# Projection that begins with the values, picks and last stores handed to the gates' stage, and a routing that finds four blocks of tokens itself

**Profile.** The page is one execution under the profiler, slowest core; times in us unless marked ns, Lnnn a source line. Parts: engine busy times, 40 slices in busy tenths (PEclk is TensorE's granted clock), DMA queues, the critical chain, the costliest instruction groups (busy, mean ns, idle before and its releaser), DMA issues. The chain is left out here.

```text
span 1861.8 us, 25577 instructions
## 1 busy us (share of the span) xinstructions
PE 1715.6 (92%) x8596; PEld 1421.3 (76%) x8596; DVE 1318.6 (71%) x1777; ACT 824.4 (44%) x968; POOL 413.5 (22%) x315
## 2 busy tenths in 40 slices
PE   6999989999999989999959897756999999999996
PEld 5777768787888868899958686645888888888874
DVE  4247895799991018777529943275999999999894
ACT  5355311221111225568620111234777777777773
POOL 1211230232222210000002100063333332333342
PEclk8999999999999989999959999968999999999998
DMA  4722341322222536648057423287999999999992
GB/s 158 203 102 102 136 148 47 122 100 91 102 102 91 147 101 124 146 107 180 18 206 290 180 87 124 100 307 297 380 387 381 383 372 359 374 365 379 373 374 86
DMA packets 131323, 378.39 MB, mean 203 GB/s; under 512 B 37311, under 2 KB 41407, under 8 KB 131116
## 3 DMA queue, kind: packets, MB, share of 16 engines
q1 hardware_dynamic: 113764, 350.91, 54.4%
q0 software_dynamic: 17488, 26.53, 4.0%
HBM read 336.48 MB, written 67.63 MB: 217 GB/s over the span
## 5 line engine op out<-in xcount | busy, mean ns | idle before, releaser
L1663 DVE TENSOR_TENSOR ex_wl<-ex_raw,ex_wh 128x2048 fp32r<-128x2048 f32 x191 | 435.7, 2286 | 43.5 <-ACT ex_wh L1659 43.0
L1659 ACT ACTIVATE ex_wh<-ex_raw 128x2048 fp32r<-128x2048 f32 x192 | 368.3, 1919 | 152.3 <-PE ex_upp L2218 62.5
L76 PE MATMUL sg_gp<-hT_hi,gs_wh 128*128 128x512 f32 x512 | 200.5, 392 | 3.2 <-PEq L65 3.2
L78 PE MATMUL sg_gp<-hT_hi,gs_wl 128*128 128x512 f32 x512 | 199.9, 390 | 0.0
L77 PE MATMUL sg_gp<-hT_lo,gs_wh 128*128 128x512 f32 x512 | 199.7, 390 | 0.0
L795 ACT ACTIVATE gs_wh<-gs_raw 128x1024 fp32r<-128x1024 f32 x30 | 31.8, 1061 | 263.1 <-PE sg_gp L78 263.1
L1178 DVE TENSOR_TENSOR_SCAN at_keep<-at_t 128x128 f32<-128x128 f32 (+7 forms) x32 | 43.2, 1350 | 127.9 <-POOL at_keep L1106 122.5
L740 POOL TENSOR_TENSOR gs_wl<-gs_raw,gs_wh 128x1024 fp32r<-128x1024 f32 x30 | 72.0, 2401 | 251.1 <-ACT gs_wh L795 251.1
L1274 PE MATMUL at_ops<-at_v,at_pT 128*128 128x65 f32 (+1 forms) x984 | 125.6, 270 | 0.0
L1274 PEld LDWEIGHTS at_ops<-at_v,at_pT 128*128 128x128 f32 x984 | 121.1, 193 | 0.8
L76 PEld LDWEIGHTS sg_gp<-hT_hi,gs_wh 128*128 128x128 f32 x512 | 96.5, 188 | 24.1 <-issue 4.3
(11 more groups left out here) (294 smaller groups left out, 3895.1 us busy)
## 6 DMA issues: line engine op xcount, KB each, us to landing
ex_raw<-in_w_expert_up SPq DMA_DIRECT2D x128, 1024.0 KB
ex_raw<-in_w_expert_down SPq DMA_DIRECT2D x64, 1024.0 KB
gs_raw<-in_w_gate SPq DMA_DIRECT2D x32, 512.0 KB
gatesT<-sg_go SPq DMA_DIRECT2D x32, 512.0 KB, 2.6
mg_g<-gatesT SPq DMA_DIRECT2D x8, 2048.0 KB
gs_raw<-in_w_qk SPq DMA_DIRECT2D x17, 512.0 KB
qkh<-pj_oh SPq DMA_DIRECT2D x17, 512.0 KB, 2.6
qkl<-pj_ol SPq DMA_DIRECT2D x17, 512.0 KB, 3.9
```

What stands on the lines that cost most here:

```text
L76: pe.matmul(out, a_hi, b_hi, start=(k == 0), stop=False)
L78: last = pe.matmul(out, a_lo, b_hi, start=False, stop=(k == len(lhs) - 1))
L1659: act.activation(ring.wh[r][:, :, :], ring.raw[slot][:, :, :], ACT.Copy).then_inc(ring.w_high, 1)
L1663: dve.tensor_tensor(ring.wl[r][:, :, :], ring.raw[slot][:, :, :], ring.wh[r][:, :, :].bitcast(F32), ALU.subtract).then_inc(ring.w_low, 1)
```

**Old kernel.**

| | us |
|---|---|
| median of 3 runs (lowest to highest) | 1860.86 (1859.58 to 1861.18) |
| the profiled execution, its own time | 1863.44 |
| its span in the profile | 1861.8 |
| TensorE busy | 1715.6 (92%) |
| VectorE busy | 1318.6 (71%) |
| ScalarE busy | 824.4 (44%) |
| GpSimd busy | 413.5 (22%) |

**Task.**

```python
h = rms_norm(x, norm_mix_g)
proj = h @ w_in        # q, k, v of four mixers, the indexer's q, k, w, and 4096 gate columns
...
score = einsum('bqh,bqhs->bqs', wi * IDX_HEADS ** -0.5, relu(idx_logits))   # indexer
score = where(kpos <= qpos, score, -inf)
_, idx = top_k(score, 256)                 # keys that the sparse mixer may see
...
merged = sum(sigmoid(gate_b) * (mixer_b @ w_branch[b]))
x = x + merged @ w_out
h2 = rms_norm(x, norm_ffn_g)
# router: best of 4 groups, then the best two of its 8 experts, each token
# tokens sorted by expert into blocks of 128; each block: (silu(xi @ w_g) * (xi @ w_u)) @ w_down
x = x + sum over the two experts of gate * y
```

**Change tried.** In `project` the value pieces are loaded, split and multiplied first, the value tiles as soon as their tokens are turned, with the remaining turns between their matmuls; their output goes through the two buffers that the chunks' outputs use later, and the chunks follow. VectorE picks no keys in the last chunk, and no longer after it: 16 rounds stay, and 16 go into a loop in `select_and_gate`. The stores of the last chunks are no longer waited for at the end of `project` but in `select_and_gate`, ahead of the first loads of attention heads. In `route_and_experts` the tokens of blocks 2 and 3 are found on the chip too and gathered without the table, the table's scatters are issued around these gathers, VectorE and not GpSimd splits the first weights, and the second expert's weights are loaded only after the first two gathers have landed.

```diff
+V_PIECES = 6
+GATE_PIECE = V_PIECES + QK_CHUNKS
 UNITS = [(i, h) for i in (7, 2, 6, 3, 5, 4) for h in range(NH)]
 PICK_PAIRS = ((7, 2), (6, 3), (5, 4))
 FIRST_UNIT_CHUNK = 5
+EARLY_ROUNDS = (QK_CHUNKS - FIRST_UNIT_CHUNK - 2) + (QK_CHUNKS - FIRST_UNIT_CHUNK - 6)
...
+            if p >= V_PIECES:
+                c = p - V_PIECES
+                return flat(wh[c % 2][:, :, :]), flat(wl[c % 2][:, :, :]), raw[p % 3][:, :]
+            if p < 4:
+                return flat(vh[:, 2 * p:2 * p + 2, :]), flat(vl[:, 2 * p:2 * p + 2, :]), raw[p % 3][:, :]
+            j = (p - 4) * 4
             return flat(vh1[:, j:j + 4, :]), flat(vl1[:, j:j + 4, :]), raw[p % 3][:, 0:4 * V1]
...
+            def store_v(n):
+                half, t = divmod(n, NT)
+                sp.wait_ge(v_evacuated, n + 1)
+                f, w = (n_ // HD * (HD + 1) for n_ in ((0, HALF) if half == 0 else (HALF, V1)))
+                sp.dma_start(vtok[t * P:(t + 1) * P, f:f + w], v_stage[n % 2][:, 0:w]).then_inc(v_stored[n % 2], 16)
...
             load_x(0)
             load_x(1)
+            load(0)
             sp.dma_start(g[:, :], a["norm_mix_g"].to_broadcast([P, D])).then_inc(g_loaded, 16)
             load_x(2)
-            load(0)
             load(1)
+            load(2)
             load_x(3)
             load_x(4)
-            load(2)
+            load(3)
+            load_x(5)
+            load(4)
+            load_x(6)
+            load(5)
+            load_x(7)
             sp.dma_start(gc[:, :], a["gain_cols"]).then_inc(gain_loaded, 16)
-            for t in range(5, NT):
-                load_x(t)
-            load(3)
-            load(4)
+            load(V_PIECES)
+            chunks = {1: 1, 4: 2, 8: 3, 11: 4}
+            for n in range(2 * NT):
+                store_v(n)
+                if n in chunks:
+                    load(V_PIECES + chunks[n])
...
-            sp.wait_ge(stored, 32 * QK_CHUNKS)
-            for s in range(3):
-                sp.wait_ge(v_stored[s], 16 * len(range(s, 2 * NT, 3)))
+            for s in range(2):
+                sp.wait_ge(v_stored[s], 16 * NT)
...
-            for p in range(QK_CHUNKS):
-                low(p)
-            pool.wait_ge(added, len(UNITS))
-            pool.wait_ge(x_turned, NT)
-            for s in range(3):
-                pool.memset(with_one(xt[s], HALF)[:, :, HD:HD + 1], 1.0).then_inc(ones_set, 1)
-            for p in range(QK_CHUNKS, pieces):
+            for p in range(pieces):
...
                 if k:
                     act.wait_ge(stored, 32 * k)
+                else:
+                    for s in range(2):
+                        act.wait_ge(v_stored[s], 16 * NT)
                 act.activation(oh[:, :], ob[:, :], ACT.Copy).then_inc(o_high, 1)
...
+            def v_out(n):
+                w = HALF if n < NT else V1
+                act.wait_ge(v_multiplied, n + 1)
+                if n >= 2:
+                    act.wait_ge(v_stored[n % 2], 16 * (n // 2))
+                else:
+                    act.wait_ge(ones_set, 2)
+                act.activation(with_one(v_stage[n % 2], w)[:, :, 0:HD], v_bank(n)[:, 0:w].rearrange(
+                    "p (h d) -> p h d", d=HD), ACT.Copy).then_inc(v_evacuated, 1)
...
             root(0)
             root(1)
-            h_hi(0)
-            root(2)
-            h_hi(1)
-            high(0)
-            for t in range(3, NT):
-                root(t)
-                h_hi(t - 1)
-                if t == 3:
-                    high(1)
+            for t in range(NT - 2):
+                if t < 4:
+                    high(t)
+                h_hi(t)
+                root(t + 2)
+            h_hi(NT - 2)
             h_hi(NT - 1)
-            for p in (2,):
-                high(p)
+            after_v = {0: 4, 2: 5, 5: V_PIECES, 8: V_PIECES + 1}
+            for n in range(2 * NT):
+                v_out(n)
+                if n in after_v:
+                    high(after_v[n])
+            high(V_PIECES + 2)
...
-                if ck > FIRST_UNIT_CHUNK + 5:
+                if FIRST_UNIT_CHUNK + 5 < ck < QK_CHUNKS:
...
-                if ck > FIRST_UNIT_CHUNK + 1:
+                if FIRST_UNIT_CHUNK + 1 < ck < QK_CHUNKS:
...
-            while rounds[0] < TOPK // 8:
-                pick_round()
-            dve.wait_ge(picked, 2 + 4 * (TOPK // 8))
-            for acc in accs:
-                dve.tensor_scalar(acc, acc, (PICKED + UNSEEN) / 2, NEG, ALU.is_gt, ALU.mult).then_inc(picked, 1)
-            dve.wait_ge(picked, 4 + 4 * (TOPK // 8))
+            assert rounds[0] == EARLY_ROUNDS, rounds
+            dve.wait_ge(picked, 2 + 4 * EARLY_ROUNDS)
...
+            def v_tile(n, halves, w, between={}):
+                rows = slice(n % NT * P, (n % NT + 1) * P)
+                bank = v_bank(n)
+                pe.wait_ge(h_low, min(n, NT - 1) + 1)
+                if n >= 4:
+                    pe.wait_ge(v_evacuated, n - 3)
+                for q in range(KC):
+                    if n == 0 and q % 2 == 0:
+                        pe.wait_ge(w_low, q // 2 + 1)
+                    pe.matmul(bank[:, 0:w], hT[0][:, q, rows], halves[0][:, q, :], start=(q == 0), stop=False)
+                    pe.matmul(bank[:, 0:w], hT[0][:, q, rows], halves[1][:, q, :], start=False, stop=False)
+                    last = pe.matmul(bank[:, 0:w], hT[1][:, q, rows], halves[0][:, q, :], start=False, stop=(q == KC - 1))
+                    if q == KC - 1:
+                        last.then_inc(v_multiplied, 1)
+                    if q in between:
+                        turn_x(between[q])
+
+            for t in range(3):
                 turn_x(t)
-            pe.wait_ge(h_low, 4)
-            half(0, 0, {2: lambda: turn_x(5), 7: lambda: turn_x(6)})
-            half(1, 0, {1: lambda: turn_x(7)})
-            pe.wait_ge(h_low, NT)
+            turns = [{1: 3, 5: 4}, {1: 5, 5: 6}, {1: 7}]
+            for n in range(NT):
+                v_tile(n, (vh, vl), HALF, turns[n] if n < len(turns) else {})
+            pe.wait_ge(w_low, V_PIECES)
+            for n in range(NT, 2 * NT):
+                v_tile(n, (vh1, vl1), V1)
+            half(0, 0)
             half(0, 1)
+            half(1, 0)
...
-            pe.wait_ge(w_low, QK_CHUNKS + 4)
-            for n in range(NT):
-                v_tile(n, (vh, vl), HALF)
-            pe.wait_ge(w_low, GATE_PIECE)
-            for n in range(NT, 2 * NT):
-                v_tile(n, (vh1, vl1), V1)
...
+                    sp.wait_ge(stream.stored, 32 * QK_CHUNKS)
...
-            for number, pair in enumerate(PICK_PAIRS[1:]):
+            for number, pair in enumerate(PICK_PAIRS):
+                pick_rounds = TOPK // 8
                 accs = [selm[:, sel_at[i]:sel_at[i] + i + 1, :].rearrange("p b k -> p (b k)") for i in pair]
-                for i in pair:
-                    diagonal = selm[:, sel_at[i] + i, :]
-                    dve.tensor_tensor(diagonal, diagonal, later[:, :], ALU.add).then_inc(picked, 1)
+                if number == 0:
+                    pick_rounds -= EARLY_ROUNDS
+                    dve.sem_inc(picked, 2)
+                else:
+                    for i in pair:
+                        diagonal = selm[:, sel_at[i] + i, :]
+                        dve.tensor_tensor(diagonal, diagonal, later[:, :], ALU.add).then_inc(picked, 1)
                 n += 2
 
-
-                with dve.Fori(0, TOPK // 8) as rnd:
+                with dve.Fori(0, pick_rounds) as rnd:
...
             sp.wait_ge(planned, 1)
+            for s in range(2):
+                sp.wait_ge(gathered[s], 16)
...
-                dve.tensor_scalar(ids_x[b][:, 0:1], ids_ps[:, b, 0:1], ids_ps[:, b, 1:2], float(T), ALU.add,
+                dve.tensor_scalar(found[:, b:b + 1], ids_ps[:, b, 0:1], ids_ps[:, b, 1:2], float(T), ALU.add,
                                   ALU.add).then_inc(ids_ready, 1)
 
+            def find_next(b):
+                step(dve.tensor_scalar(shifted[:, :, :], posf[:, :, :], -float(b * P), None, ALU.add))
+                dve.wait_ge(ids_ready, b)
+                find(b, shifted)
...
+            low_in_route(IN_ROUTE[0])
             low_in_route(IN_ROUTE[1])
             x_lo(0, 0)
-            for p in IN_ROUTE[2:]:
-                low_in_route(p)
+            low_in_route(IN_ROUTE[2])
+            find_next(2)
+            low_in_route(IN_ROUTE[3])
+            number_tokens(2)
             x_lo(1, 1)
+            find_next(3)
+            number_tokens(3)
...
-            p = IN_ROUTE[0]
-            pool.wait_ge(ring.w_high, p + 1)
-            pool.tensor_tensor(ring.wl[p % RING][:, :, :], ring.raw[p][:, :, :], ring.wh[p % RING][:, :, :].bitcast(F32),
-                               ALU.subtract).then_inc(ring.w_low, 1)
...
-            for s in range(2):
-                pool.wait_ge(cleared, 2)
-                pool.wait_ge(ids_ready, s + 1)
-                pool.indirect_dma_start(xg[s][:, :], None, h2d[:, :],
```

(191 more changed lines are left out.)

1 line of the change is left out of this document (removed).

**After the run.** The edit hardly moved the run time (-0.37%).

| | before | after |
|---|---|---|
| median, us (8 runs each) | 1860.22 | 1854.19 |
| lowest to highest | 1858.82 to 1862.17 | 1848.76 to 1857.40 |
| the profiled execution's own time | 1863.44 | 1848.76 |
| its span | 1861.8 | 1846.8 |

The ratio is 0.9963, with a 95% interval of 0.9951 to 0.9975: about 7 us faster, a third of what was forecast. The profiled execution of after is the shortest of its eight and that of before is longer than any of its eight, so the two traces differ by 15.0 us where the medians differ by 6.0; what follows is read with that in mind.

The account below looks back on a forecast made before the run. TensorE was taken to bound most of the kernel, the change acting where it idles. Terms -8 - 3 + 1.5 - 4.5 - 8 = -22, with -20 likeliest after the weight stream's share: 1841 us, range 1828 to 1853.

Parts of the forecast that it names:

- 9.5 from the projection: Projection: -8 for the values first (wait and clock), -3 at the start, +1.5 for the longer tail.
- 12.5 from the routing: Routing: -4.5 for the comparison without GpSimd's split, -8 for the gather waits and an earlier first gather.
- 2 that the stream of expert weights would keep: Expert loop: weights stream without much room and loads begin after the gathers, so -22 becomes -20 as likeliest.
- The wait of 6.3 us for the value weights: First value tile: TensorE's wait for GpSimd's low part, behind the indexer's sums, loses its cause: -6 us.
- The start: Kernel start: of TensorE's 16.1 us wait for scaled tokens only -3 us, as all four split weight pieces are needed.
- The tail: Between the stages, 3.2 us idle: a split of the last chunk replaces a short copy and landing store, +1.5 us.
- the clock, for which the forecast had 2: First value tile: perhaps -2 us more, since the clock falls after such a pause.
- the comparison of 5.21 us: Routing: a small VectorE comparison on the chain, beside GpSimd's split of a weight pair; about -4.5 us without it.
- The wait of 16.3 us for block 2: Routing: block 2, found on the chip, no longer waits for the table; -7 us after about 9 given back.
- The 9 us that were to be given back: Routing: the first output read still waits for the table, holding VectorE's block 0 addition and splits: about 9 of 16.3.
- the removed waits and the clock, for which the forecast had 22: Whole change before the stream's share: -8 - 3 + 1.5 - 4.5 - 8 = -22 us.
- the stream keeps more because it starts late: Expert loop: loads beginning after the gathers could keep a few us; if they set the end, about 1868 us.

**Why the prediction was wrong in size, though right in direction.**

**The main cause: what the projection saved did not reach the end.** The kernel after is 7 us faster (ratio 0.9963, 0.9951 to 0.9975). Forecast were 20: 9.5 from the projection and 12.5 from the routing, less 2 that the stream of expert weights would keep. With the projection changed alone the kernel took 1858.66 us, 1.5 us less than before (ratio 0.9992, 0.9982 to 1.0001). With the routing changed alone it took 1852.65 us, 7 us less (0.9964, 0.9952 to 0.9975), all of the whole change's gain. So of the 13 us missing some 8 are the projection's and some 4 the routing's, by these ratios. The step that failed most is one that the forecast took without giving a reason: that the time saved in the projection is saved at the end too, with nothing lost in the stages between. In the trace of the kernel with the projection alone, of an execution that took 1858.53 us and so about the median, the attention begins 8.0 us sooner than in before, and the first weight load of the expert stage 2.5 us sooner. The weight stream isn't what took the rest: from that load to the end after takes 650.5 us, and the kernel with the routing alone 649.1, although the expert stage of after begins 5 us sooner.

**Where it went, and what the forecast didn't count at all: the clock in the attention.** In that trace the granted clock falls to 0.50 for some 20 us from about 738 us on, in a stage that the change doesn't touch, and the attention takes 5.8 us longer than in the trace of after. Three of five profiles with the new projection show such a fall, none of four with the old one. The gain of 8 us is then down to 0.3 to 2.5 us at the start of the expert stage. After's profile is one of the two without it, and the shortest of its eight runs. Of the ten runs with the projection alone the two with the highest mean granted clock (0.961 and 0.962) took 1855.0 and 1855.3 us, the other eight (0.956 to 0.960) 1857.3 to 1861.0. That most of the runs without a profile have the fall is likely from this, but not shown. Why it comes with the new projection wasn't tested and stays open: TensorE was busy for 2.6 of the 4 us just before the clock fell, and in the trace of after for 2.6 of the same 4 us, and there the clock stayed up.

**The projection's own sum: forecast -9.5, measured -8.0 where its stage ends.** The gates' stage begins at 318.5 us and not at 326.5. The wait of 6.3 us for the value weights went, as foreseen (0.4 is left). The start gave 1.2 us of waits and not 3. The tail grew from 3.2 to 6.7 us, by 3.5 and not 1.5: the last low part takes 2.52 us where an equal one takes 1.21, and it runs beside GpSimd's last weight split. The rest of the 8.0 us (about 4.4, the difference) is put down to the clock, for which the forecast had 2: the mean granted clock from 20 to 40 us is 0.95 for 0.81, and from 240 to 260 us 1.00 for 0.83. No run tests that by itself.

**The stream of expert weights: forecast to keep 2 us, and it keeps some 12 of what TensorE could gain in the expert stage.** From the stage's first weight load to the end the trace of after is 9.1 us shorter than that of before (650.5 for 659.6; two other traces with the old routing have 656.7 and 657.1, so the gain is 6 to 9). With the loop's weight loads cut to 58% of their bytes in both kernels (the light stream) it is 21.3 us shorter (632.5 for 653.8), and the kernel 24.2 us faster (1856.45 to 1832.25) instead of 7. With the full stream the DMA share in the loop is 0.98 to 1.01 in both kernels, at 367 to 381 GB/s. Of the 12.2 us by which the two gains differ, 2.9 are the routing's, lost ahead of block 4 (8.5 for 11.4); there the stream counts for 1 us more than forecast. The other 9.3 are a quicker pace from block 4 on that the forecast didn't know of. The rows for this limit were in the profile of before: a DMA share of 1.0 beside a TensorE that was busy all the time meant that two limits lay together, and shortening the one leaves the other. The Trainium skill, "DMA: Bandwidth & Descriptors", section "Bandwidth", gives 341 GB/s for loads of 1 MB and 425 for 16 MB, issued from GpSimd on a core that streams alone; the measured rate of these 1 MB loads, issued from SyncE with gathers and scatters beside them, lies between.

**The routing: forecast -12.5 before the stream, measured -8.5 to block 4 under the full stream, and -11.4 under the light one.** Its mechanisms were right. Without GpSimd's split beside it, the comparison of 5.21 us takes 0.44, so -4.8 for a forecast of -4.5. The wait of 16.3 us for block 2 went. The 9 us that were to be given back, because VectorE can't add block 0 before the first read of the output (the rows that it adds to) lands, came as one wait of 10.0 (4.7 under the light stream, where that read takes 4.21 us and not 7.56), and a wait of 5.3 us for VectorE's `ex_act` came with it. With that read issued early the kernel took 1852.74 us, at most some 2 us less: what TensorE doesn't wait for there it waits for later, for weights.

**An unforeseen gain that came to nothing.** The change adds a tile of 16 bytes on each partition, the tiles behind it move, and the loop's matmuls come each some 0.229 us and not 0.233; a block takes 17.81 us and not 18.12. From block 4 to the end that makes most of the 9.9 us between the two kernels with the light stream (535.7 for 545.6). The kernel before with such an unused tile had the pace and took 1861.34 us, no less than before (0.9995, 0.9986 to 1.0004): under the full stream the pace is worth nothing. So of the 24.2 us under the light stream about 14 are left for the removed waits and the clock, for which the forecast had 22. Of the four runs of after with the light stream two took 1828 and 1830 us, at mean granted clocks of 0.965 and 0.964, and two 1834 and 1836 at 0.961; the longer ones may have the fall in the attention, but have no trace.

**A theory that fell.** That the stream keeps more because it starts late, as the forecast had it (the loads of the second expert began at 1223.7 us in both traces) doesn't hold: with the routing alone changed they began at 1229.2 us and the kernel took 1852.65 us, and without their wait for the gathers they began 11 us sooner, counted from the stage's first load, and the kernel took 1852.37 us. Whether both holds at the stage's start (these loads' wait and the late read) would give more if removed together stays open.

**What to carry to other kernels.**

Measure the parts of a change alone before explaining the whole: here one half brought all of the gain and the other next to nothing. Before counting a gain in or just ahead of a long loop, look in that loop for a second engine or the DMA with a share near 1.0: the gain is kept only as far as nothing else runs as tight as the engine that it was won on. A light version of the suspected stream, in the kernel before as well as in the one after, tells in two runs how much of a change is hidden by it. And before a gain is counted to the end, compare the granted clock of the stages behind it in several profiles.

**What the runs showed of the hardware that was not expected.**

- Moving the tiles of the expert stage by 16 bytes on each partition changed the pace of 128x512 matmuls at full granted clock from some 0.233 to 0.229 us each, in every profile with the 16 bytes and in none without. Which tile's place does it wasn't tried.
- Two VectorE operations with two inputs from SBUF took far longer beside a GpSimd subtraction: 5.21 us for 0.44 (128x256, beside one of 4.53 us) and 2.52 for 1.21 (128x1024, beside one of 2.35). The Trainium skill, "GPSIMD Engine Reference", section "Specifications", says that GpSimd shares its SBUF interfaces with VectorE and contends with instructions that have two SBUF inputs; these rows agree. With the projection changed alone GpSimd's split of 4.53 us is still there but starts 0.45 us behind the comparison: the comparison takes 0.43 us, and a scan of 128x32 just behind it 4.16 where it takes 0.22 in before. So it is the overlap that costs, and not the place of the tile, which also differs between before and after.
- The same attention, at nearly the same time of its start (678.54 and 678.78 us), ran from 720 to 780 us with the granted clock at 1.00 in one trace, and with 20 us at 0.50 in another.
